# Front of an eight-core transformer kernel: context dots on a PSUM copy of c_ctx, modulation rows between its steps and done a pair sooner, gates and tokens turned by transposes

## What was changed

- The context dots read silu(c_ctx) from PSUM. Once the first 16 dots are done, ACT copies silu(c) from `c_row_ps` to SBUF (`c_row`), then silu(c_ctx) over it (`change_c`), and after the 32nd dot silu(c) back. One ctx dot that stood ahead of `h_low(0, 6, 8)` now stands with the others. `job_done` is divided into `dot_done` and `job_done`.
- `modulate_first` is gone: ACT modulates all eight tiles of segments 2 to 4.
- All context dots are done before `square_sums(4)`. Six rows are used inside the front (two ahead of `h_low(3)`, four ahead of `h_low(4)`), reading `c_row` in SBUF.
- `JOBS_V` is 38; each of pairs 0 to 6 uses 3 + 3 rows, pair 7 none.
- `gate_diag` and `rstd_diag` are gone. PE transposes the gate column, spread with stride 0, against ident (8 transposes for 2 products). DVE and ACT scale one half of x each into `y_gated`, and PE transposes that.
- SP's load of the rotary table waits for `c_changed` in place of the normalised segments and `lam_sum`.

```diff
-JOBS_V = 34
-JOBS_STEP = [(2, 4), (3, 3), (3, 3), (3, 3), (3, 3), (3, 3), (3, 3), (2, 2)]
+JOBS_V = 38
+JOBS_STEP = [(3, 3), (3, 3), (3, 3), (3, 3), (3, 3), (3, 3), (3, 3), (0, 0)]
...
-                pe.wait_ge(diag_ready, KT * (s["s"] + 1))
+                pe.wait_ge(gates_ready, s["s"] + 1)
                 wait(pe, g_ready, 2 * s["s"])
-                for half in range(2):
-                    done = pe.matmul(bank[gate_bank(s) + half], ones, diag[:, 4 * half:4 * half + 4], start=True, stop=True)
+                for k in range(KT):
+                    gate = G[:, s["s"] * KT + k:s["s"] * KT + k + 1].to_broadcast([P, P])
+                    done = pe.transpose(bank[gate_bank(s) + k // 4][:, k % 4 * P:(k % 4 + 1) * P], gate, ident)
...
-                        done = pe.matmul(pre_tile(k), x_res[:, k * P:(k + 1) * P], rstd_diag[:], start=True, stop=True)
+                        done = pe.transpose(pre_tile(k), yt[:, k * P:(k + 1) * P], ident)
...
             def h_parts(s):
-                act.wait_ge(job_done, FIRST + 4 * s)
-                modulate_rest(s, 4, 8)
+                act.wait_ge(dot_done, FIRST + 4 * s)
+                modulate_rest(s, 0, 8)
...
+            def change_c(row_, dots):
+                act.wait_ge(dot_done, dots)
+                act.wait_ge(c_kept, 1)
+                act.activation(c_row_ps, row_[:], ACT.Copy).then_inc(c_changed, 1)
...
+            act.wait_ge(dot_done, FIRST)
+            act.activation(c_row[:], c_row_ps, ACT.Copy).then_inc(c_kept, 1)
             squares(2)
+            change_c(cctx_row, FIRST)
             split_hi(4)
...
             v_copy(8)
+            change_c(c_row, NFIRST)
             h_parts(NSEG - 1)
-            act.wait_ge(job_done, NFIRST)
-            act.activation(c_row[:], c_row_ps, ACT.Copy).then_inc(c_copied, 1)
...
+            def pre_normalize(s):
+                act.wait_ge(prstd_ready, 2 * s["s"])
+                act.activation(yt[:, HALF:D], x_res[:, HALF:D], ACT.Copy, scale=rstd).then_inc(xn_act, 1)
...
-                    dot(ada0_rows(j, 1), cctx_row[:], modc[:, j:j + 1], ada0_rows(j, 1))
+                    dot(ada0_rows(j, 1), c_row_ps, modc[:, j:j + 1], ada0_rows(j, 1), dot_done)
...
-                dve.tensor_scalar(rstd_diag[:], ident, rstd, None, ALU.mult).then_inc(rdiag_ready, 1)
+                dve.tensor_scalar(yt[:, 0:HALF], x_res[:, 0:HALF], rstd, None, ALU.mult).then_inc(xn_dve, 1)
```

More of the change, by code:

```diff
@@ L250, in build @@
         ident, ones = col(P), col(P)
+        lamv = small[:, place[0]:place[0] + 4 * DH].rearrange("p (n d) -> p n d", n=4)
         on, q_cos = col(P), col(P)
@@ L696, in pre_transposes @@
             def pre_transposes(s):
-                pe.wait_ge(rdiag_ready, s["s"])
                 for pair in range(KT // 2):
+                    if pair == 0:
+                        pe.wait_ge(xn_dve, s["s"])
+                    if pair == 2:
+                        pe.wait_ge(xn_act, s["s"])
                     if pair >= 2:
@@ L1090, in normalize, with dot @@
                                   ALU.mult).then_inc(y_ready, 1)
-            def dot(weights, c, dst, product):
-                dve.tensor_tensor_reduce(product, weights, c, 1.0, 0.0, ALU.mult, ALU.add, dst).then_inc(job_done, 1)
+            def dot(weights, c, dst, product, done):
+                dve.tensor_tensor_reduce(product, weights, c, 1.0, 0.0, ALU.mult, ALU.add, dst).then_inc(done, 1)
             def job(n, c):
@@ L1098, in job @@
                 dve.wait_ge(ada_in[place], 16 * (fill + 1))
-                dot(ada[place][:], c, mod[:, JOBS[n]:JOBS[n] + 1], ada[place][:])
+                dot(ada[place][:], c, mod[:, JOBS[n]:JOBS[n] + 1], ada[place][:], job_done)
             def first_mods(m, A_, first, end):
@@ L1114, in h_low @@
                                   ALU.subtract).then_inc(h_lo, 1)
[L1116 to L1121, removed]
             def first_dots(first, end):
@@ L1168, in _ @@
             square_sums(2)
-            ctx_dots(1, 4)
+            dve.wait_ge(c_changed, 1)
+            ctx_dots(0, 4)
             normalize(2)
-            modulate_first(2, 0, 4)
             square_sums(3)
-            ctx_dots(4, 8)
+            ctx_dots(4, 12)
             h_low(2, 0, 4)
@@ L1176, in _ @@
             normalize(3)
-            modulate_first(3, 0, 4)
+            ctx_dots(12, 16)
+            dve.wait_ge(dot_done, NFIRST)
+            first_mods(modc, Ac, 0, KT)
             square_sums(4)
-            ctx_dots(8, 12)
+            dve.wait_ge(c_kept, 1)
+            for n in range(2):
+                job(n, c_row[:])
             h_low(3, 0, 4)
             h_low(3, 4, 8)
-            ctx_dots(12, 16)
-            dve.wait_ge(job_done, NFIRST)
-            first_mods(modc, Ac, 0, KT)
             normalize(4)
-            dve.wait_ge(mods_ready, KT // 2 + 1)
-            modulate_first(4, 0, 4)
+            for n in range(2, 6):
+                job(n, c_row[:])
+            h_low(4, 0, 4)
+            h_low(4, 4, 8)
+            dve.wait_ge(c_changed, 2)
             dve.wait_ge(lam_in, 16)
@@ L1191, in _ @@
                                          lams[:, j:j + 1]).then_inc(lam_sum, 1)
-            h_low(4, 0, 4)
-            h_low(4, 4, 8)
-            dve.wait_ge(c_copied, 1)
-            for n in range(JOBS_V):
+            for n in range(6, JOBS_V):
                 job(n, c_row_ps)
@@ L1412, in cT_low @@
                                   cT[:, ks, 0].bitcast(F32), ALU.subtract).then_inc(cT_lo, 1)
-            def gate_diag(s):
-                wait(dve, g_acc, s["s"])
-                for k in range(KT):
-                    dve.tensor_scalar(diag[:, k], ident, G[:, s["s"] * KT + k:s["s"] * KT + k + 1], None,
-                                      ALU.mult).then_inc(diag_ready, 1)
             def hid_low(f, b):
@@ L1429, in _ @@
                     dve.wait_ge(gates_ready, len(ST))
-                    gate_diag(s)
                     difference(NPAIR - 1)
@@ L1436, in _ @@
                     post_lo_upto(s["q_end"] + AHEAD_LO[s["kind"]])
-                    gate_diag(ST[s["s"] + 1])
                 elif s["kind"] == "F":
```

48 lines of the change are left out of this document (20 added, 28 removed).

## What the kernel has to compute

```python
mod_x = (silu(c) @ w_ada[i] + b_ada[i])        # shift, scale, gate of mixer and FFN
mod_c = silu(c_ctx) @ w_ada[i] + b_ada[i]      # for the context tokens
hx = rms_norm(x, g_mix_pre[i]) * (1 + sc_m) + sh_m
yx = mixer(hx)                                 # layer 0: keys and values of ctx as well
x = x + g_m * rms_norm(yx, g_mix_post[i])
x = x + g_f * rms_norm(swiglu(rms_norm(x, g_ffn_pre[i]) * (1 + sc_f) + sh_f), g_ffn_post[i])
```

## Baseline

| | us |
|---|---|
| median of 3 runs | 713.23 (713.17 to 713.44) |
| profiled execution | 707.73 |
| its slowest core, core 6 (span) | 705.9 |
| its fastest core, core 1 (span) | 675.5 |
| busy on core 6: PE, DVE, ACT, POOL | 618.8, 560.2, 329.9, 90.4 |
| DMA ring rows in the chain that ended last | 9% of the span |

### Profiler output for the unedited kernel

One profiled execution on the slowest core, in us unless ns is written; L12 is line 12 of the kernel. 1 busy time (PEld: TensorE's weight loads), 2 busy tenths in 40 slices (PEclk: granted clock), 3 DMA queues, 4 the chain that ended last, 5 costly groups with the idle time before them and its releaser, 6 DMA issues.

```text
span 705.9 us, 7449 instructions; the slowest of 8 cores (675.5 to 705.9 us)
## 1 busy us (share of the span) xinstructions
PE 618.8 (88%) x2720; PEld 507.4 (72%) x2720; DVE 560.2 (79%) x748; ACT 329.9 (47%) x414; POOL 90.4 (13%) x58
## 2 busy tenths in 40 slices
PE   5486979999689999988989398999988988999996
PEld 2265758888578897877877276888867766888885
DVE  3998889666788889989789487999987586878782
ACT  4456343213022232242232467777768446766750
POOL 0146001402202303302300110000000100000000
PEclk9999978888768889999999698999997866888887
DMA  8992501999944544543521999999999654999930
GB/s 250 341 335 102 178 1 39 308 321 308 313 171 150 178 149 149 179 152 147 149 90 61 296 329 329 332 341 342 347 327 340 233 190 167 305 341 343 356 144 30
DMA packets 32022, 161.74 MB, mean 229 GB/s; under 512 B 3441, under 2 KB 3825, under 8 KB 20721
## 3 DMA queue, kind: packets, MB, share of 16 engines
q1 hardware_dynamic: 29106, 150.77, 63.4%
q10 hardware_dynamic: 2880, 10.49, 4.4%
HBM read 160.72 MB, written 0.52 MB: 228 GB/s over the span
## 4 chain that ended last, share of the span: by engine, by line
PE 29%; DVE 28%; issue 23%; DMA 13%; ACT 5%; POOL 1%; ACTq 0%; SPq 0%; DVEq 0%; POOLq 0%
DMA ada_ring<-in_w_adaT 9%; PE ps L512 6%; PE ps L513 6%; PE ps L514 6%; DVE ada_ring L1094 5%; DVE ada_first L1094 4%; DMA post_raw<-in_w_post 3%; DVE post_split L1286 2%; PE ps L605 2%; DVE small L1204 2%; PE ps L589 2%; DMA ada_first<-in_w_adaT 2%; PE ps L590 2%; PE ps L591 2%; DVE rope_partner L1242 2%
## 5 line engine op out<-in xcount | busy, mean ns | idle before, releaser
L1286 DVE TENSOR_TENSOR post_split<-post_raw,post_split 128x2048 fp32r<-128x2048 f32 x82 | 184.2, 2287 | 32.4 <-ACT post_split L935 32.3
L935 ACT ACTIVATE post_split<-post_raw 128x2048 fp32r<-128x2048 f32 x82 | 153.6, 1910 | 24.5 <-DMA post_raw<-in_w_post 14.6
L512 PE MATMUL ps<-post_split,hT 128*128 128x512 f32 x208 | 89.4, 430 | 0.0
L513 PE MATMUL ps<-post_split,hT 128*128 128x512 f32 x208 | 87.0, 418 | 0.0
L514 PE MATMUL ps<-post_split,hT 128*128 128x512 f32 x208 | 86.7, 417 | 0.0
L589 PE MATMUL ps<-h_all,wqk_split 128*128 128x512 f32 (+1 forms) x192 | 73.8, 384 | 6.1 <-DVE rope_partner L1245 6.1
L512 PE MATMUL ps<-wv_split,h_all 128*128 128x512 f32 x160 | 69.4, 434 | 8.2 <-DVE h_all L1113 5.0
L590 PE MATMUL ps<-h_all,wqk_split 128*128 128x512 f32 (+1 forms) x192 | 72.0, 375 | 0.0
L591 PE MATMUL ps<-h_all,wqk_split 128*128 128x512 f32 (+1 forms) x192 | 71.9, 374 | 0.0
L1094 DVE CUSTOM_DVE_ANT_0 ada_ring<-ada_ring,c_row 128x1024 f32<-128x1024 f32 x46 | 65.6, 1455 | 4.9 <-DMA ada_ring<-in_w_adaT 4.8
L513 PE MATMUL ps<-wv_split,h_all 128*128 128x512 f32 x160 | 68.2, 426 | 0.0
(11 more groups left out here) (160 smaller groups left out, 1082.9 us busy)
## 6 DMA issues: line engine op xcount, KB each, us to landing
post_raw<-in_w_post SPq DMA_DIRECT2D x82, 1024.0 KB, 10.7
ada_ring<-in_w_adaT SPq DMA_DIRECT2D x80, 512.0 KB, 5.1
ada_first<-in_w_adaT SPq DMA_DIRECT2D x8, 1024.0 KB, 20.8
w_raw<-in_w_qk ACTq DMA_DIRECT2D x16, 512.0 KB, 4.2
x_seg<-in_x_segs SPq DMA_DIRECT2D x5, 1024.0 KB, 15.2
w_raw<-in_w_v SPq DMA_DIRECT2D x5, 512.0 KB, 14.1
row<-in_rows SPq DMA_DIRECT2D x4, 512.0 KB, 14.2
w_raw_wv<-in_w_v SPq DMA_DIRECT2D x2, 512.0 KB, 20.9
```

The source lines that it names most:

```text
L512: pe.matmul(acc_, x_hi, w_hi_, start=first and n == 0, stop=False)
L513: pe.matmul(acc_, x_hi, w_lo_, start=False, stop=False)
L935: act.activation(pws[:, q % PSPLIT, 0], praw[place][:], ACT.Copy).then_inc(p_hi, 1)
L1286: dve.tensor_tensor(pws[:, q % PSPLIT, 1], praw[PRAW_PLACE[q][0]][:], pws[:, q % PSPLIT, 0].bitcast(F32), ALU.subtract).then_inc(p_lo, 1)
```

## Expected

Time is lost where PE stands still on the slowest core, 6. Pair 0 -9.0, last pair -10.2 and -0.6, stage starts -1.4 sum to -21.2 us: 692.0 us for the median, own range 687 to 697, with rival A 683 to 705.

## Measured

Change in run time: -3.5%.

The changed kernel takes 692.94 us in the median (686.47 to 700.43), beside 713.20 (710.95 to 713.44) for the kernel before. The ratio is 0.9651, with a 95% interval of 0.9605 to 0.9697; it leaves out executions in which one die ran at a lower clock than the other, which the median holds. The profiled execution took 686.47 us, the slowest core being core 6 with 684.7 us; the execution that stands in the earlier trace rows had 705.9 there. The prediction's sum had given 686.5 for such an execution and 692.0 for the median.

What follows compares the result with a forecast made beforehand.

Steps and rivals of the forecast that it cites:

- Stall at `statistics(4)`, 0: Front: PE's 5.29 us stall stays, within 1.5 us either way, as four dots moved ahead use up the gain.
- Dots from PSUM: Front: three of 16 context dots stand in POOL's time; reading PSUM saves 6.5 us of DVE.
- Pair 0, -9.0: Scores of pair 0, core 6: 38 rows done by about 174 us, so they start 9.0 us earlier.
- the bound by PE's own stall of 6.1 us: Pair 0: if DVE is still late, PE's own 6.1 us stall bounds the gain from below.
- Last pair, -10.2 and -0.6: Pair 7: piece 0 is loaded before ACT wants it, saving 10.2 us; dropping gate_diag saves 0.6 us.
- Starts of stages, 3 x -0.45: Three stage starts: first product some 0.9 us earlier, half taken back by PE's slow clock; -1.4 us in all.
- Rival B: Stage starts: transposes leave PE at its low level, +5.8 us over three stages, 698 us; chance 0.08.
- Rival A: First FFN: denser work lowers the clock and takes a part back, 12.2 us, 704 us; chance 0.15.
- C: Pair 0: the rows stay late, its gain is gone while the last pair's stays, 701 us; chance 0.06.
- D: Last stage: with fewer stalls the low mean clock ends sooner, -12, 680 us; chance 0.08.
- E: First FFN: denser start leaves PE at its lower level, so slower, 722 us at 30 us of such work; chance 0.05.

Runs made afterwards that it cites:

- the first repeat: The changed kernel itself, unchanged, run again in a later group: 692.96 us, ratio 0.950 to the kernel before.
- the two repeats: The changed kernel itself, unchanged, run again in two later groups: 692.96 us the first time, 684.24 us the second.
- the one with the diagonals: The changed kernel with both diagonals (gate_diag and ident x rstd) put back in place of the transposes: 672.01 us, ratio 0.9678 to the kernel before.

## Looking back

### Why the prediction came out, and what in it did not

- **The total** was met to within 1 us, but its terms were not, and that they cancelled is luck. Ahead of the stages the change is worth about 24 us and not 21, and in the profiled execution the stages took 2.9 of them back.
- **Stall at `statistics(4)`, 0.** It stayed: 4.84 us for 5.29. The run without it showed more than the prediction had said: removing it brings nothing either.
- **Dots from PSUM** behaved as the earlier trace rows let expect, 1.14 us of pitch throughout. Before, four of the 16 stood in POOL's time on core 6 and not three (61.2, 64.5, 67.8 and 106.9 us). The prediction booked their gain as spent on the dots moved ahead. Taken away, they cost 4.6 to 6.9 us at the query sum of pair 7: they were a part of why the rows came early.
- **Pair 0, -9.0.** The scores of pair 0 came 8.0 us earlier on core 6, but not in the way that was worked out. The 38th row ended at 178.0 us and not 174, so PE still stood 3.06 us. In return PE was there sooner: chunk 1 ended at 188.02 - 3.06 = 185.0 us and not 188.4, since its clock in the values was 0.87 and not 0.82. And the term was undersized for what follows. The query sum of pair 7 moved by 13.6 us in the mean (364.6 to 351.0, over the three profiles), and the runs split it: the six early rows -8.0 (359.0 to 351.0), the rest of the new front -11.7 (370.7 to 359.0), four more rows ahead +6.1 (364.6 to 370.7), each to within some 2 us. The step that failed is the bound by PE's own stall of 6.1 us. It was drawn from core 6, whose PE worked at 0.82 in the values. Where PE is faster it only stands longer for DVE, whose query sum of pair 0 stands right behind the last row (row 174.5, query sum 175.7 in the mean). The run with the transposes alone, with the old front, has all cores at 1.00 in the values, stalls of 16 to 23 us in place of 6 to 20, and the query sum of pair 7 at 364.4, where the kernel before, with six cores at 0.82, has 364.6. In the first repeat the changed kernel has 352.4 on cores at 1.00 and 354.3 at 0.81. So it is mostly the rows, paced by transfers, that set it. With four rows fewer ahead this ends: there the cores at 0.82 come 11 us later than those at 1.00. Of the new front, neither ACT's modulation in place of DVE's nor the moved dots were tried alone.
- **Last pair, -10.2 and -0.6.** 9.9 us on core 6, and 9.5 to 9.6 by adding or taking away the counts alone. The mechanism was right, and so was the size (9.9 of 10.8), but the four rows that it moves were not priced apart: net it is worth 3.4 to 5.1.
- **Starts of stages, 3 x -0.45.** No start gained: 0.7 to 0.8 us at the first product, all of it and up to 0.3 more lost behind it to products at 1.2 GHz (+0.5 in the pair of cores shown). The whole edit is within its interval of nothing. Rival B had the mechanism; its price of 1.9 us a stage was about twice too high.
- **Rival A** has its sign in the profile after, a first FFN at 0.85 and 9.8 us longer. The change doesn't always bring it: the two repeats had that stage at 1.00 on all cores. Counting cores at 1.00 in the first FFN over all profiles: 16 of 24 in kernels with the old front, 64 of 88 in those with the new one. The Trainium skill (TensorE: Matmul & The Clock Gate, Part 1) describes the limit as one for a whole die; the rows above, with cores of one die at both levels, do not agree. What chooses the cores and the stage was not settled by these runs. Nor is it shown that the change had no part in the result's own group: all five executions of the changed kernel there have every core at a mean clock of 0.82 to 0.91, while the profile of the kernel before has 0.875 to 0.957.
- **C, D, E** did not happen: the rows were early, the last stage kept a low mean clock (0.85 in 580 to 680 us), and no FFN stretch shown was under 0.81.
- The signs named in advance: dots of 1.14, row 6 at 113 (112.7), scores at 194 (195.4), no stand at piece 0, the stall at `statistics(4)` kept: all there. A PE stall of 3.06 us at pair 0, where under 1 was expected, was the sign that rows still set that place, and the clock in the first FFN was the sign of A.

None of the versions tried is shown to beat the changed kernel; the one with the diagonals can't be told from it.

### What to carry to other kernels

Cut the timeline at a few fixed events and compare the pieces on all cores before crediting a change with anything: here one execution's total agreed with a sum of which three terms were off. A stall of the busiest engine is worth only what the next wait lets through, so ask of each what is late next, and try it alone. When a block of work is moved from one place to another, price its cost at both: here the pace of the transfers at the one (4.5 to 6.1 us for four rows, 1.1 to 1.5 each), and at the other not the 1.14 us of a dot but 2.0 where the partner on the port met it, and 2.5 to 3.4 over all pairs.

### What the hardware showed beyond that

- The low level falls on neighbouring cores together (0 and 1, 2 and 3, 4 and 5, 6 and 7) and stage by stage: 2, 4 or 6 cores of the eight at 0.81 in one dense stage, the others at or near 1.00, in ten of the fourteen profiles. A dense FFN stage costs 12 to 13 us more there, which is more than most edits bring; the kernel before, unchanged, took 694.2, 706.8, 713.2 and 720.1 us in the median of four groups.
- Once, in the profile after, all eight cores had values between the two, 0.86 to 0.88 in the values (100 to 170 us) and 0.83 to 0.88 in the first FFN (430 to 510 us).
- A dot with both inputs in SBUF is 1.22 us alone and 3.4 us beside POOL's subtraction, while one with an input in PSUM keeps 1.22 beside it (60.36 us above; POOL works from 59.29 to 66.35).
